# One copy of the last two columns of both PSUM banks of an up projection step, in place of one copy per bank

**Profile.** One profiled execution on the slowest core, in us unless ns is written; L12 is line 12 of the kernel. 1 busy time (PEld: TensorE's weight loads), 2 busy tenths in 40 slices (PEclk: granted clock), 3 DMA queues, 4 the chain that ended last, 5 costly groups with the idle time before them and its releaser, 6 DMA issues.

```text
span 3568.2 us, 56338 instructions; the slowest of 8 cores (3537.3 to 3568.2 us)
## 1 busy us (share of the span) xinstructions
PE 3227.5 (90%) x15128; PEld 1393.9 (39%) x15128; DVE 2138.2 (60%) x3013; ACT 1913.1 (54%) x3790; POOL 1317.4 (37%) x1519
## 2 busy tenths in 40 slices
PE   5598889878989999989999998999999999999999
PEld 1133334333434444334444444343343444434444
DVE  4386283663856838274684855648286683837554
ACT  4466265543654826556482655546466383655542
POOL 3748433363350713313161450413335061331422
PEclk9799999999999999999999999999999999999999
DMA  8599743796454433234454433334344443323344
GB/s 241 175 286 298 254 149 118 261 310 211 149 179 154 144 129 124 102 119 150 145 174 149 137 133 117 119 120 153 112 153 157 163 150 128 119 102 119 123 139 153
DMA packets 175969, 572.92 MB, mean 161 GB/s; under 512 B 20530, under 2 KB 28594, under 8 KB 169522
## 3 DMA queue, kind: packets, MB, share of 16 engines
q1 hardware_dynamic: 166450, 535.77, 45.3%
q10 hardware_dynamic: 9216, 33.56, 2.7%
HBM read 498.86 MB, written 70.39 MB: 160 GB/s over the span
## 4 chain that ended last, share of the span: by engine, by line
PE 61%; DVE 13%; issue 8%; DMA 7%; ACT 5%; POOL 3%; SPq 0%; DVEq 0%; ACTq 0%; POOLq 0%
PE psum L707 24%; PE psum L722 15%; PE psum L691 4%; PE psum L672 3%; DVE agv L1115 3%; PE psum L680 3%; DVE acc L1072 3%; PE psum L805 3%; PE psum L733 2%; DVE fxn L1042 2%; PE psum L763 2%; POOL actb L1284 1%; DMA wd<-w_down_b 1%; ACT ra L927 1%; DMA stage<-w_down 1%
## 5 line engine op out<-in xcount | busy, mean ns | idle before, releaser
L707 PE MATMUL psum<-fxn,wup 128*128 128x512 bf16 x6144 | 1391.4, 382 | 72.5 <-DVE agv L1119 31.5
L707 PEld LDWEIGHTS psum<-fxn,wup 128*128 128x128 bf16 x6144 | 598.7, 98 | 835.7 <-issue 147.6
L948 ACT ACTIVATE agv<-psum,ffnc 128x512 f32<-128x512 f32 x768 | 590.6, 781 | 445.7 <-PE psum L707 375.3
L722 PE MATMUL psum<-actb,wd 128*128 128x512 bf16 x3072 | 722.3, 390 | 46.7 <-POOL actb L1284 24.0
L1115 DVE SCALAR_TENSOR_TENSOR agv<-psum,ffnc,agv 128x511 f32<-128x511 f32 x768 | 571.4, 744 | 196.9 <-ACT tails_f L952 173.3
L1119 DVE SCALAR_TENSOR_TENSOR agv<-psum,ffnc,agv 128x510 f32<-128x510 f32 x768 | 574.9, 749 | 82.0 <-DVE agv L1115 2.8
L1284 POOL TENSOR_TENSOR actb<-agv 128x512 bf16<-128x512 f32 x384 | 522.3, 1372 | 202.1 <-ACT agv L963 124.0
L1270 POOL TENSOR_TENSOR agv<-agv,hal 128x4 f32<-128x4 f32 x288 | 67.4, 234 | 1384.7 <-DVE agv L1115 1364.6
L1034 DVE TENSOR_TENSOR h<-psum,h 128x512 f32<-128x512 f32 x256 | 176.8, 691 | 508.8 <-PE psum L722 325.7
L722 PEld LDWEIGHTS psum<-actb,wd 128*128 128x128 bf16 x3072 | 295.3, 100 | 460.0 <-issue 148.5
L1179 DVE TENSOR_TENSOR attT<-psum,rec 128x256 bf16<-128x256 f32 x128 | 54.4, 425 | 381.9 <-ACT rec L1014 381.9
(11 more groups left out here) (101 smaller groups left out, 3396.6 us busy)
## 6 DMA issues: line engine op xcount, KB each, us to landing
wup<-w_up_b SPq DMA_DIRECT2D x336, 512.0 KB, 3.7
wd<-w_down_b SPq DMA_DIRECT2D x112, 768.0 KB, 4.7
stage<-w_up SPq DMA_DIRECT2D x48, 1024.0 KB, 10.5
w_up_b<-wup SPq DMA_DIRECT2D x48, 512.0 KB, 11.0
stage<-w_down SPq DMA_DIRECT2D x32, 768.0 KB, 8.8
lw<-w_in_b SPq DMA_DIRECT2D x77, 256.0 KB, 3.3
lw<-w_gate_b SPq DMA_DIRECT2D x77, 256.0 KB, 4.1
lw<-w_out_b SPq DMA_DIRECT2D x56, 352.0 KB, 6.0
```

The costliest lines, as they stand in the source:

```text
L707: i = pe.matmul(bk, w[:, k, g, :], f_xn[:, k, :], start=k == 0, stop=k == KD - 1)
L722: i = pe.matmul(ps[b], wd_s[n % 2][:, k, :], actb[:, k, :], start=k == 0, stop=k == NPAIR - 1)
L948: act.activation(out=acc[:, g, :], in_=ps[b], func=AF.Identity, bias=ffnc[:, l, ch, 3:4], scale=ffnc[:, l, ch, 2:3]).then_inc(facc_full)
```

**Old kernel.**

| | before |
|---|---|
| time, median of 2 runs | 3731.19 us (3568.61 to 3893.78) |
| the profiled execution | 3571.26 us |
| its span, slowest core | 3568.2 us |
| spans of the 8 cores | 3537.3 to 3568.2 us |
| granted TensorE clock of the cores | 0.966 to 0.972 |
| TensorE busy | 3227.5 us (90%) |
| VectorE busy | 2138.2 us (60%) |
| ScalarE busy | 1913.1 us (54%) |
| GpSimd busy | 1317.4 us (37%) |
| up projection matmuls (L707) | 1391.4 us, 6144 |
| tail copies (L952) | 768 of 0.163 us (median) |

**Reference program.**

```python
D_MODEL, BATCH, SEQ, D_FF, FFN_CONV_WIDTH = 1024, 16, 2048, 3072, 3

def causal_depthwise_conv(x, w, b):
    k_w = w.shape[0]
    s = x.shape[1]
    xp = jnp.pad(x, ((0, 0), (k_w - 1, 0), (0, 0)))
    out = b
    for k in range(k_w):
        out = out + xp[:, k:k + s] * w[k]
    return out

def conv_ffn(hn, w_up, conv_w, conv_b, w_down):
    up = causal_depthwise_conv(hn @ w_up, conv_w, conv_b)
    gate, val = jnp.split(up, 2, axis=-1)
    return (jax.nn.gelu(gate) * val) @ w_down
```

**Patch.** ScalarE's two copies of an up step become one: after both banks are scaled, one instruction reads the last two columns of both banks (seen as 128 x 2 x 2) and writes the two chunks' tails. The semaphore `ftail_full` now counts steps, not banks, so both first taps of a step wait for the step's one copy; the wait for the halo of the previous tile stands ahead of it.

```diff
@@ ScalarE, "up"
                     act.activation(out=acc[:, g, :], in_=ps[b], func=AF.Identity, bias=ffnc[:, l, ch, 3:4],
                                    scale=ffnc[:, l, ch, 2:3]).then_inc(facc_full)
-                    if t > 0 and c == 0 and g == 0:
-                        act.wait_ge(fhalo_step, 4 * (nth[("fhalo", s, l, t)] + 1))
-                    act.activation(out=tails_f[s][l][:, ch, :], in_=ps[b][:, T - 2:T], func=AF.Copy).then_inc(ftail_full)
+                if t > 0 and c == 0:
+                    act.wait_ge(fhalo_step, 4 * (nth[("fhalo", s, l, t)] + 1))
+                both = psum_t[:, (b - 1) * 512:(b + 1) * 512].rearrange("p (a b) -> p a b", a=2)
+                act.activation(out=tails_f[s][l][:, c:48:NPAIR, :], in_=both[:, :, T - 2:T], func=AF.Copy).then_inc(ftail_full)
@@ VectorE, "up"
                 for g in range(2):
                     ch = g * NPAIR + c
                     b, n = bank_of[u + (g,)]
-                    dve.wait_ge(ftail_full, 2 * n_up + g + 1)
+                    dve.wait_ge(ftail_full, n_up + 1)
@@ GpSimd, "fhalo"
-                pool.wait_ge(ftail_full, 2 * nth[("up", s, l, t - 1, NPAIR - 1)] + 2)
+                pool.wait_ge(ftail_full, nth[("up", s, l, t - 1, NPAIR - 1)] + 1)
```

**Effect.** The kernel now needs 0.92% more time.

The kernel after takes 3600.13 us (median of 11 runs) against 3568.45 us for the kernel before (median of 10), which is 31.7 us more. The ratio is 1.0092, with a 95% interval of [1.0078, 1.0106]: slower by 0.9%, clear of noise, and inside 2%.

A forecast was written before the change was run, and what follows sets the result against it. TensorE was taken to bound the kernel where the change acts, with short VectorE or ScalarE stretches. 18 + 15 + 5 - 5, about 33 us, over 3568 us gave 3600 us, range 3565 to 3665.

The forecast's parts named there:

- What the copies were worth: ScalarE, up steps: 384 of 768 tail copies removed give back 20 to 60 us, about 5 us of it on the path.
- How much later the taps start: VectorE, first tap of bank g=0: begins near 2438.4 us instead of 2436.78 us, 1.6 us later.
- The rotary steps: TensorE's waits for the rotary product (23.6 us, 16 times) grow about 1 us each, some new ones appear: 15 us.
- The down projection: Its second half waits for the up stage's last product in all 16 stages; taps 0.7 to 1.6 us later: about 18 us.
- Bank release: TensorE's waits for bank release (31.5 us, 37 times) grow little, 5 us, because banks are double buffered.
- The base of the sum: The undisturbed time of the kernel before, 3568 us, to which the terms were added.
- The rival of 3680 us: All 72 rotary steps and stretches behind exponentials lose 1.2 us each, adding some 115 us; slower by over 2%, chance 0.20.

**Why the kernel got slower, and where the prediction held.**

**The cause.** VectorE's taps of an up step's first bank used to start after that bank's own copy, while TensorE was still filling the second bank. With one copy for both banks they wait until the second bank is filled and scaled as well. Moving that wait alone, with both copies kept, took 3600.99 us, as the changed kernel does (3600.13 us); letting the first tap start early again, with one copy per step kept, took 3564 to 3566 us, as the kernel before does (3568.45 us). Both directions agree, so the moved wait is shown to be the main cause, and the merged copy is cleared. The wait reaches TensorE through banks that come back later (30.4 to 45.9 us of waiting, mean of the cores), rotary products that come later (21.9 to 32.5 us) and query projections that wait for VectorE (16.6 to 20.6 us).

**What the copies were worth.** I put the gain from 384 fewer copies at about 5 us, since ScalarE is 54% busy and seldom ends a wait. Held, as far as it can be seen: with the wait moved, the kernel with two copies is slower than the kernel before by a ratio of 1.0094 and the one with the merged copy by 1.0092, 0.7 us apart; with one copy and an early tap the mean over the cores of one execution is 4 us below the kernel before, and part of that may come from the tap, which there waits for no copy at all. Neither is clear of noise. A copy of 2 columns lasts 163 ns and one of 4 columns 165 ns, so merging does save nearly a whole instruction; it only saves it on an engine with time to spare.

**How much later the taps start.** I read 1.6 us from one step of the timeline of an attention stage. In the last stage the first tap of the second bank starts 1.73 us later relative to that bank's scaling, and VectorE waits for copies 106.5 us more in all, over 149 more places. Held in size for a step in which VectorE has nothing else queued; at most steps TensorE loses nothing (0.0 us).

**The rotary steps.** I expected 15 us more in TensorE's waits for VectorE's rotary product: about 1 us more in each of 16 waits, and some new ones. The wait for the rotary product went from 23.6 to 33.6 us, and that of the next query projection for VectorE from 16.5 to 21.8 us: 15.3 us together (14.6 in the mean of the cores). The sum held, but not by the way I gave. The old waits grew by about 0.2 us or less in a typical stage (1.08 to 1.30 and 1.65 to 1.77 us; the second is the very wait that I had read in the timeline), and nearly all the rest is one new wait of 1.1 to 1.5 us per attention stage, at step 6. Having waited there, TensorE arrives later at the two waits behind.

**The down projection: this step failed.** I expected about 18 us, because the last product of each of the 16 up stages would come 0.7 to 1.6 us later and the second half of the down projection waits for it. That wait was 21.7 us before and 22.1 us after (21.2 and 22.1 in the mean). I had taken its 16 occurrences for one in each of the 16 stages. They are not: they stand in six of the recurrent stages, up to three in each. In a typical attention stage the last product lands 4 us after the down projection starts (3 us in the kernel after), and TensorE waits for none there. In a typical recurrent stage it lands 12.2 us after that start in both kernels: TensorE starts the down projection as much later as the product comes, because it has already waited for VectorE's taps, at the last up step and at the start of the down projection (1.7 us over all stages before, 4.1 us after). Where the lag does appear is in the last stage, whose down projection waits for the products 1.0 us more.

**Bank release: this term was mis-sized.** I gave it 5 us, on the ground that banks are double buffered and two steps of matmuls lie between uses. It measured 14.6 us (31.5 to 46.1 us; 15.5 in the mean). The ground is off by the code: two steps of 3.6 us lie between the starts of two uses, but from a bank being full to its next use it is one step and a half, 5.4 us of matmuls, and in that time ScalarE's and VectorE's queues ahead of the taps have to be worked off. Delaying the first bank's return to that of the second, with nothing else changed, cost about 60 us, of which 52 us are this wait: in the recurrent stages a bank often comes back just in time.

**The sum.** 3600 us was forecast and 3600.13 us measured, but that the two agree is luck, through offsetting terms: the down stage was about 17 us too dear, bank release about 10 us too cheap, and neither the bank waits at the start of the down projection (2.4 us) nor the shorter time at TensorE's lower clock level (busy time down by 4.6 us) was in the sum at all. What made the clock higher was not tested. The base of the sum, 3568 us, was the time of the profiled execution and not the median of the two runs then known, 3731.19 us, against which 3600 us would be a gain; with ten runs the kernel before takes 3568.45 us, so the base held. The rival of 3680 us, in which every rotary step and every batch of exponentials loses 1.2 us, did not come: such steps lose 0.4 to 1.5 us, and only three or four of each stage do.

**The wait cannot just be dropped.** A merged copy reads the first bank while VectorE would want to read it for its taps. The Trainium skill, "PSUM — Partial Sum Buffer", section "PSUM bank collisions raise a hardware error", says that two engines which access one bank and quadrant at the same time collide, two reads included, and that the hardware does not arbitrate. No run here shows it; it is why the early-tap kernel copies from the second bank alone, which leaves the gate's halo out, and a merged copy of both banks with an early tap was not tried.

**What to carry to other kernels.**

When two small instructions are merged into one, look first at who waits for them: the merged one can start only when the later of its inputs is ready, and every consumer of the earlier input inherits that wait. Price the instruction saved at its engine's share of the chain of waits, and the moved wait at the steps where the consumer idles already. Count in which stages a wait occurs before multiplying it by the number of stages: here 16 waits stood in six stages. A lag that was paid at one wait hardly showed at the next one behind it (1.65 to 1.77 us in the rotary steps, 21.2 to 22.1 us ahead of the down projection), so it should not be added again there. And before small waits of two kernels are compared, take the mean over the cores: one of them fell by 4.7 us between the slowest cores and by 0.7 us in the mean.

**What the runs showed of the hardware.**

A ScalarE copy out of PSUM costs the same for 2 columns (163 ns, median of 768) as for 2 columns of each of two banks (165 ns, median of 384), so the strided access across banks adds 2 ns. In the timeline the next ScalarE instruction starts about 0.05 us after such a copy starts (3493.89 and 3493.95 us), so its price to the queue is below its duration: 384 fewer copies took 62.6 us (384 x 0.163) of durations away, while ScalarE's busy time fell by 23.4 us.

With the first bank of each up step held back until the second is free, TensorE waited 52 us more for banks and its granted clock fell too: in the up steps of the recurrent stages the time at the lower level (1.2 GHz) rose from 14.1 to 73.2 us per core, and TensorE's busy time there from 874 to 898 us. So that edit cost more than its waits. Whether the pauses lowered the clock is not shown: with the later taps alone TensorE also waited more, and the time at the lower level fell, from 221 to 203 us over the span.
